# Two weight pieces in flight at a time instead of as many as the ring of slots allows

## What was changed

The sync engine waits, before it issues piece n, until piece n - 2 has landed. The wait for the slot stays ahead of it. The load of `mem` has no such wait of its own. Pieces, bytes, order, queue and the gathers on GpSimd's queue are the same.

```diff
--- before.py
+++ after.py
@@ -61,6 +61,7 @@
 
 
 OCTET = 8
+IN_FLIGHT = 2
 FINE = 3
 OWN_W = OWN + OCTET - 1
 PAST_W = PAST + OCTET - 1
@@ -245,6 +246,8 @@
             def load(n):
                 if n >= SLOTS:
                     sp.wait_ge(w_used, n - SLOTS + 1)
+                if n >= IN_FLIGHT:
+                    sp.wait_ge(w_here[(n - IN_FLIGHT) % SLOTS], 16 * ((n - IN_FLIGHT) // SLOTS + 1))
                 if n in subs:
                     sp.dma_start(ring[:, n % SLOTS, 0:D], subkeys[subs.index(n)]).then_inc(w_here[n % SLOTS], 16)
                 else:
```

## What the kernel has to compute

```python
for l in range(DEPTH):
    h = rmsnorm(x, ln_mix[l])
    proj = h @ w_in[l]
    hq, hf, hi, hg, mq, mk, mv, ga, gb = jnp.split(proj, IN_OFFSETS, axis=-1)
    ya = hgrn2(hq, hf, hi, hg, lb_all[l], hg_norm[l])
    yb = moba(mq, mk, mv, rel_bias)
    z = jax.nn.sigmoid(ga) * (ya @ w_up_a[l]) + jax.nn.sigmoid(gb) * (yb @ w_up_b[l])
    x = x + z @ w_out[l]
    h = rmsnorm(x, ln_cross[l])
    x = x + cross_attn(h, rmsnorm(mem, ln_mem[l]), wq_x[l], wk_x[l], wv_x[l], wo_x[l])
    h = rmsnorm(x, ln_ffn[l])
    x = x + peer(h, peer_query[l], peer_subkeys[l], peer_u[l], peer_v[l])
return rmsnorm(x, ln_final)
```

```python
    u = expert_u[e_idx]
    act = jax.nn.gelu(jnp.einsum('td,thkd->thk', xc, u).astype(jnp.float32))
    coef = (w * act).astype(xc.dtype)
    return jnp.einsum('thk,thkd->td', coef, expert_v[e_idx])
```

## The kernel as it stood

| | |
|---|---|
| median of 3 runs | 292.35 us (290.8 to 292.52) |
| the profiled execution, its own time | 291.33 us |
| its span, slowest core | 290.0 us (all cores: 287.1 to 290.0) |
| PE busy | 187.1 us (65%) |
| DVE busy | 114.7 us (40%) |
| POOL busy | 59.4 us (20%) |
| ACT busy | 42.5 us (15%) |
| moved by DMA | 93.89 MB, mean 324 GB/s |
| in the chain that ended last | DMA 43%, PE 37% |

### One profiled run, no edit

The page is one execution under the profiler, slowest core; times in us unless marked ns, Lnnn a source line. Parts: engine busy times, 40 slices in busy tenths (PEclk is TensorE's granted clock), DMA queues, the critical chain, the costliest instruction groups (busy, mean ns, idle before and its releaser), DMA issues.

```text
span 290.0 us, 3991 instructions; the slowest of 8 cores (287.1 to 290.0 us)
## 1 busy us (share of the span) xinstructions
PE 187.1 (65%) x1654; PEld 103.7 (36%) x1654; DVE 114.7 (40%) x278; ACT 42.5 (15%) x112; POOL 59.4 (20%) x73
## 2 busy tenths in 40 slices
PE   1599999999999967477686568213028642332434
PEld 0588888754654534103573126101001100000001
DVE  0810068954051311001110006604999845545471
ACT  1210031320144211010101102001031100000003
POOL 3419911000000000000000002752018653610000
PEclk9999999999999999656899758655555555555557
DMA  7999999999999999999999999999999999999980
GB/s 156 324 348 332 355 332 341 346 336 354 344 338 311 340 332 312 350 344 347 347 337 347 321 366 327 308 338 342 298 340 340 337 349 341 344 347 341 313 296 31
DMA packets 14006, 93.89 MB, mean 324 GB/s; under 512 B 1631, under 2 KB 1952, under 8 KB 3236
## 3 DMA queue, kind: packets, MB, share of 16 engines
q1 hardware_dynamic: 8784, 60.00, 61.4%
q0 software_dynamic: 5056, 33.56, 34.5%
q10 hardware_dynamic: 148, 0.08, 0.1%
HBM read 93.50 MB, written 0.13 MB: 323 GB/s over the span
## 4 chain that ended last, share of the span: by engine, by line
DMA 43%; PE 37%; another core or an unknown queue 6%; DVE 5%; POOL 3%; issue 2%; ACT 2%; SPq 1%; ACTq 0%; DVEq 0%; POOLq 0%
PE bank L342 33%; DMA ring<-in_weights 22%; DMA ring<-in_experts,arena 19%; POOL ring L306 2%; DMA relb<-in_rel_bias 2%; PE bank L602 1%; POOL memT L281 1%; DVE arena L995 1%; DVE arena L921 1%; PE bank L381 1%; PE bank L504 1%; DVE arena L918 1%; SPq L251 1%; ACT arena L748 0%
## 5 line engine op out<-in xcount | busy, mean ns | idle before, releaser
L306 POOL DMA_INDIRECT ring<-in_experts,arena x36 | 37.4, 1038 | 167.8 <-DVE arena L939 127.5
L342 PE MATMUL bank<-ring,arena 128*32 128x256 f32 (+3 forms) x704 | 65.8, 404 | 7.5 <-ACT arena L652 3.5
L602 PE MATMUL bank<-ring,arena 128*32 128x256 f32 x248 | 33.5, 633 | 51.2 <-DVE arena L989 48.1
L995 DVE SCALAR_TENSOR_TENSOR arena<-ring,arena 128x1024 f32<-128x1024 f32 x32 | 39.1, 1223 | 26.1 <-DMA ring<-in_experts,arena 24.2
L342 PEld LDWEIGHTS bank<-ring,arena 128*32 128x32 f32 (+1 forms) x704 | 31.0, 121 | 37.6 <-issue 18.2
L602 PEld LDWEIGHTS bank<-ring,arena 128*32 128x32 f32 x248 | 6.3, 140 | 78.3 <-DVE arena L989 72.7
L342 PE MATMUL bank<-arena,ring 128*128 128x256 f32 x128 | 29.6, 394 | 0.0
L342 PE MATMUL bank<-ring,xg 128*32 128x256 f32 x192 | 16.7, 487 | 15.5 <-DMA ring<-in_weights 15.5
L342 PEld LDWEIGHTS bank<-arena,ring 128*128 128x128 f32 x128 | 25.2, 199 | 4.2 <-issue 0.6
L758 ACT ACTIVATE arena<-arena 128x1 f32<-128x1 f32 x32 | 6.5, 205 | 63.7 <-DVE arena L995 62.5
L342 PEld LDWEIGHTS bank<-ring,xg 128*32 128x32 f32 x192 | 6.2, 129 | 23.9 <-DMA ring<-in_weights 18.2
(11 more groups left out here) (188 smaller groups left out, 171.8 us busy)
## 6 DMA issues: line engine op xcount, KB each, us to landing
ring<-in_weights SPq DMA_DIRECT2D x54, 1024.0 KB, 30.4
x_sb<-in_xT SPq DMA_DIRECT2D x2, 512.0 KB, 6.5
mem_sb<-in_mem SPq DMA_DIRECT2D x1, 1024.0 KB, 35.6
ring<-in_subkeys SPq DMA_DIRECT2D x2, 512.0 KB, 32.5
ring<-in_experts,arena POOLq DMA_INDIRECT x36, 29.1
out<-arena SPq DMA_DIRECT2D x1, 128.0 KB, 1.7
pack<-in_packed SPq DMA_DIRECT2D x1, 96.5 KB, 3.0
onehot_sb<-in_onehot ACTq DMA_DIRECT2D x1, 41.2 KB
```

The lines of the kernel that those rows point to most:

```text
L306: pool.indirect_dma_start(dst, None, table, bass.IndirectOffsetOnAxis(ap=index.bitcast(u32), axis=0)).then_inc(here, 16)
L342: return nc.tensor.matmul(o, lhsT, rhs, start=start, stop=stop)
L602: last = nc.tensor.matmul(y[j * OWN:(j + 1) * OWN, 0:T].rearrange("p (b c) -> p b c", c=P), l["cd"][:, n % 4, :], v[:, j], start=False, st ...
L995: STT(out=l["junk"], in0=ring[:, slot(n), 0:D], scalar=1.0, in1=l["H"], op0=ALU.mult, op1=ALU.mult, accum_out=l["dots"][:, n:n + 1]).then_ ...
```

## Measured

The kernel now needs 7.8% more time.

| | before | after |
|---|---|---|
| median | 292.44 us (290.8 to 292.89, 4 runs) | 314.69 us (313.55 to 315.96, 4 runs) |
| span of the profiled execution, slowest core | 290.0 us | 313.1 us |
| DMA, mean over the span | 324 GB/s | 300 GB/s |
| PE busy | 187.1 us | 195.7 us |
| DVE busy | 114.7 us | 114.8 us |

The ratio is 1.078 (95% interval 1.075 to 1.082), slower by 22 to 23 us. Against a forecast of 295 us (290.5 to 306) both the size and the range missed. Some executions run slower, with the cores of one die at a lower granted clock; the times given are of the others, which leaves one run for the kernel with pieces halved by partitions and a wait, and the trace of the kernel with grouped releases is read on the undisturbed die.

The account below looks back on a forecast made before the run. The prediction took the DMA transfers to bound the kernel. It added 2.7 us of idle engines (0.05 us per piece, 54 times) to 292.4 us, giving 295.1 us; it predicted 295 us, between 290.5 and 306 us.

Parts of the forecast that it names:

- what bounds the kernel: From the second slice to the last but two, DMA engines are busy nine tenths or more, at about 340 GB/s.
- a loss reaches the end: While pieces stream: a byte not moved then is moved later, so time the engines lose reaches the end almost whole.
- the ring would not decide: At the slot wait: ten of fourteen slots in flight, about four landed and unused, so the slot is free in time.
- the round trip after each landing: Per piece: landing, sync engine's wake-up, issue, first bytes; about 1.3 us fixed plus 0.65 us issue, together 2.0 us.
- the slowest engine: At each release: a piece's slowest engine releases the next issue; one lagging by over 1.1 us makes the others idle.
- the term of the idle time: At the weight pieces: engines idle an estimated 0.05 us per piece, 54 times, 2.7 us.
- 1.1 us to spare: Per piece: the other piece in flight covers 3.06 us against a 2.0 us round trip, which hides on average.
- Its upper end: Top of the predicted range, 306 us: 0.25 us of idle engines per piece.
- The rival on the other side: Small loads at the start and late gathers: 1 to 3 us of waits go, 290 us; over 1% faster, chance 0.08.

## Afterwards

### Why the prediction was wrong

**Right: what bounds the kernel, and that a loss reaches the end.** The forecast said that DMA time lost while pieces stream comes back at the end almost whole. The first packet of the gathers started 18.0 us later, the last gather ended 21.4 us later, and the kernel took 22 us more (314.69 against 292.44 us, 1.078 times).

**Right: which mechanism matters, and that the ring would not decide.** The forecast named the round trip after each landing, hidden by the other piece in flight, with the slowest engine as the danger. With three pieces in flight instead of two the kernel took 291.57 us against 291.49 us of the kernel before: one more piece of cover (transfer time queued behind the piece that is awaited) removes the whole loss. With one in flight it took 407.1 us and 5.22 us per piece. The forecast also said that the wait for a free slot would rarely decide; in the changed kernel the sync engine never waits for TensorE, where it did so 34 times before.

**Wrong: the term of the idle time, 0.05 us per piece, 2.7 us in all. This is the step that failed.** Landings came 3.58 us apart instead of 3.20 us: 0.38 us per piece, over 54 pieces 20.5 us. The forecast's reason was that the round trip hides on average, with 1.1 us to spare. Three errors lie in it:

- *The spread of the engines was treated as a rare event.* The margin was 3.06 us of cover less 2.0 us of round trip, 1.1 us, and only an engine that lagged by more was to cost anything. But the sixteen engines finish a piece 1.4 us apart at the median, and the mean engine lies 0.93 us ahead of the last. That comes off the cover each time, and leaves less than 0.2 us of the 1.1 us. The Trainium skill, page "DMA: Bandwidth & Descriptors", section "Why a DMA increments its semaphore by 16 and not by 1", says that the engines of one transfer finish independently and that the semaphore counts them. The trace agrees: each piece has 16 landing marks, 1.4 us from first to last here, and in the kernel before they lay 3.0 us apart at no loss.
- *The round trip was priced from an idle moment.* The last store (1.7 us, nothing else running) and the issue gave 2.0 us. With one piece in flight, issue to running engines took 1.75 us, so the price was near for idle engines, though partly by luck: the store's 1.7 us already holds its own issue (0.35 us), to which 0.65 us for an issue were added, and an issue in the changed kernel took 0.33 us. With two in flight, issue to running engines took 2.56 us at the median in the 107 releases, of some 320, where the engines ran dry enough to see it (1.6 to 3.0 us). That makes 2.6 with the 0.06 us from landing to issue, and 2.6 + 0.93 - 3.06 = 0.5 us per piece, beside the 0.38 us measured. It is a rough check only, as these releases are picked for having run dry, and slow packets are not in it. The Trainium skill, page "DMA: Bandwidth & Descriptors", section "Anatomy of one DMA", gives about 2.0 us of fixed cost per transfer, set-up and completion together, fitted for the GpSimd path. That is another quantity than the 1.75 and 2.56 us, which end when the engines run; the nearest to it here is the last store on the sync engine's queue, 1.7 us less 0.38 us for its bytes, 1.3 us.
- *A restart costs more than the gap.* The rate fell by a factor of 1.129 (340.0 to 301.1 GB/s), of which idle engines are 1.057 (share 0.994 to 0.940) and slower packets 1.068 (0.383 to 0.409 us). With one piece in flight an engine that restarts takes an estimated 0.70 us for its first packet, against 0.31 to 0.34 us for the next ones. In the changed kernel it is 0.67 us, and about 0.5 us where an engine passes without a gap to the piece just issued. The forecast had no term for it.

**The range had the same fault.** Its upper end, 306 us, stood for 0.25 us per piece. A margin of 1.1 us with a round trip measured once, at an idle moment, and a spread not measured at all does not bound a loss that is repeated 54 times. A mean engine 1.1 us ahead of the last would have used up the whole margin, and in the kernel before it was 1.8 us ahead.

**The main cause.** With two pieces in flight, one piece (3.06 us of transfer) is all that the engines have queued when the next is released. That is less than the round trip plus the engines' spread, so over 54 releases engines run dry or take up the new piece with a slow packet, at 0.42 us per release (7.8% of 292.44 us, over 54 releases). That it is the cover at the release and not the mean volume in flight was shown by releasing the pieces three at a time: 2.8 pieces in flight on average, against 3.0 with three in flight, but one piece of cover at each of 18 releases. It took 304.3 us against 290.4 us, where three in flight lost nothing. In it, the engines were busy 98% of the time while two pieces were in flight, behind the second landing after a release, so 2 MB in flight is not slow by itself either. The cost per release, 0.79 us, is larger than the change's; the engines had more time to drift (mean to last engine 1.42 us against 0.93 us), which fits but was not tested alone.

**What stays open.** It is open why the round trip is longer with engines at work (2.56 against 1.75 us), and why a first packet is slow. It is also open whether cover is all that counts. With pieces halved by columns and four halves in flight, there were 4.9 us of cover against 2.6 us of round trip and a spread (mean to last) of 1.07 us, yet the wait cost 5.1% over the same halves without it (317.4 against 302.1 us). Little of that was idle time (2%); the packets were 7% slower, and not only at restarts. The theory that the rate goes with the bytes in flight had expected 310 to 318 us there. So a second cost of a shallow queue, for transfers of 512 KB, is not excluded. The engines of those halves drift an estimated 5.3 us (mean to last) when nothing holds them, which exceeds that cover, but that this is the reason was not tested.

**The rival on the other side** (fewer weights queued, so less contention for small loads and gathers, 290 us) is not seen: the gather stage is no shorter (first to last packet 107.4 us, against 104.0 us before), and the chain of the changed kernel runs through the weight pieces from 2.6 us on, not through the small loads.

### What to carry to other kernels

A cap on transfers in flight costs time when what is queued behind the awaited transfer lasts less than the round trip under load plus the spread of the sixteen engines. Here one piece of 3.06 us was too little (1.078 times) and two, 6.1 us, were enough (1.0008 times), so the step from harmless to costly was one transfer wide. Outlasting that sum by a little is no guarantee: with halves of 512 KB, 4.9 us of cover against 3.7 us still cost 5.1%. Price the round trip where the queue is loaded, take the engines' spread off the margin at every release, and multiply the rest by the number of releases. Three transfers in flight or ten made no difference here.

### What the runs showed of the hardware

- Splitting each 1 MB load into two of 64 partitions cut the rate from 340 to about 230 GB/s, at engines fully busy: a packet of 8 KB took 0.57 us instead of 0.383 us, and the kernel 368.3 us (1.262 times). The Trainium skill, page "DMA: Bandwidth & Descriptors", section "Rules for kernel authors", advises one transfer of 128 partitions, since both halves use the same engines anyway. The run agrees with the advice: as two halves of 64 partitions the loads made the kernel take 26% more time.
- Splitting it by columns into rows of 4 KB cost 3.7% (302.1 us), and the engines then drifted an estimated 11 us apart (first to last, from the 12.7 us that the 32 marks of a piece span) instead of 3.0 us.
- An engine's first packet after it ran dry took an estimated 0.70 us instead of 0.31 to 0.34 us, with one piece in flight; those that started 0.8 to 1.2 us after the issue took 0.87 us.
- An issue of 1 MB took the sync engine 0.33 us with two pieces in flight, and 0.71 us at the median with ten.
- With ten pieces queued the sixteen engines were 3.0 us apart (median, first to last) without harm: the rate stayed at 340 GB/s.
